# Memory cross-attention of a streaming encoder step: another order of its results, cached keys turned by VectorE

## The chip, the cores and the metric

The kernel runs on one core of a Trainium2 chip. The metric is the device time of one execution in microseconds. The kernel is one program in straight stages (norm, HGRN2 recurrence, differential attention, memory attention, merge, feed-forward, final norm) with hand-placed semaphores between the engines' instruction lists.

## The reference, cut to what matters

One encoder layer is computed for two groups of rows that share all weights: a prompt of 1024 rows and 8 running streams of 16 rows, 1152 rows in all. The change touches the memory cross-attention only:

```python
def _mem_kv(mem, g, w):                       # prompt: 256 memory rows, 4 heads of 256
    kv = (_rmsnorm(mem, g) @ w).reshape(B, M, 2, MEM_HEADS, MEM_DH)
    ...
def _mem_attention(q, mk, mv):                # both groups; the streams bring cached keys and values
    q = q.reshape(B, L, MEM_HEADS, MEM_DH)
    logits = jnp.einsum('blhd,bhmd->bhlm', q, mk.astype(q.dtype)).astype(jnp.float32) * (MEM_DH ** -0.5)
    p = jax.nn.softmax(logits, axis=-1).astype(q.dtype)
    return jnp.einsum('bhlm,bhmd->blhd', p, mv.astype(q.dtype)).reshape(B, L, MEM_HEADS * MEM_DH)
```

Per head there are: a query projection for all 1152 rows (two blocks of 128 columns), a key and a value projection of the 256 prompt memory rows (two blocks each), the prompt's scores, softmax and output, and the same for the 8 streams, each with its own cached 256x256 keys and values. Keys and values of the prompt are outputs of the kernel too.

## The kernel before

`mem_phase` (from L1413) does the four heads one after the other; heads 0 to 2 are turns of a loop, head 3 (`last`) is written out. Every weight product is made of three fp32r products (high part by high part, low by high, high by low). A weight block of 1024x128 is loaded by SyncE (`load_w`, L103), rounded to its high part by ScalarE (`round_w`, L109), and its low part is made by GpSimd (`rest_w`, L115); only then may TensorE use it (`w_parts`, L121). There are two places for a block, taken in turn, so the load of a block waits until the rest of the block two before it is made. All blocks go in one fixed sequence.

TensorE's results alternate between two groups of four PSUM banks. The list `loop_R` (L1446) names the results of a head in order; `take` waits until the group is free again, `ready` until the result is full, and `freed` gives it back. An engine does its part of each result in the order of its own list, so an instruction that waits holds all behind it on that engine.

Order of a head before: K0, K1 (keys, transposed), KR (keys as rows), S (prompt scores), V0, V1 (values, each of one weight block: for each of two row tiles 8 x 3 products of 128 columns), X, PT (turned probabilities), O0, O1 (prompt outputs), KTA, KTB (cached keys of four streams each, turned by TensorE in 16 transposes of 128x128, L1713, copied out by ScalarE and VectorE), SL (sample scores), PTS, Z, OS (sample outputs, turned inside the same result by way of `orow_r` and `orow_c`). The next head's query projection is cut into six pieces of 384 columns; each rides in the fourth bank of another result (`riders`, L1451), computed when that result is taken: on V1, X, O0, SL, PTS and Z.

SyncE's list of a head (L1465 to L1474): the first value block, the first query block, 8 loads each of cached keys and values of 256 KB (in alternation), then the second value block, the second query block and the next head's two key blocks. Before the loop, the prompt's memory rows are normed, turned (N0, N1) and split into high and low parts while the last query blocks of head 0 (Q0, Q1) are computed. The change also uses what the differential attention already does at L964 to L967 and L1216: there each load brings 32 partitions of cached keys in pieces of 128 bytes, and VectorE turns them in 32x32 blocks.

Of the kernel before, what the change touches and what calls it, by code (L numbers as in the profile page):

```python
# [1412 lines left out]
def mem_phase(g):  # L1413
# [18 lines left out]
    consts_in, cb = g.consts, g.cb  # L1432
    kc_in, vc_in, sq_r, root_r, scaled, mhi_r, mlo_r, zero_r, qp_r = (g.sem(n) for n in (
# [5 lines left out]
    orow_r, orow_c = g.sem("mem_sample_rows"), g.sem("mem_sample_rows_copied")  # L1439
    NW = 6  # L1440
    first = 2

    TK, TV, TQ = (first, first + 1), (first + 2, first + 4), (first + 3, first + 5)
    pre = Results(g, ["Q0", "Q1", "N0", "N1"])
    g.r += pre.n
    loop_R = Results(g, ["K0", "K1", "KR", "S", "V0", "V1", "X", "PT", "O0", "O1", "KTA", "KTB", "SL", "PTS", "Z", "OS"])  # L1446
    last_R = Results(g, [n for n in loop_R.k if n not in ("X", "Z")])
# [3 lines left out]
    riders = dict(zip(("V1", "X", "O0", "SL", "PTS", "Z"), [(n, c) for n in range(2) for c in range(NC)]))  # L1451

    with nc.Block() as block:
        @block.sync
        def _(sp):
# [9 lines left out]
            def head(i, following):  # L1465
                sp.wait_ge(g.full, i * loop_R.n + loop_R.base)
                for j in range(2):
                    g.load_w(sp, following[j], first + 2 + j, i, NW)
                for b in range(DEC_B):
                    for buf, src, landed in ((kc, "cache_mem_k", kc_in), (vc, "cache_mem_v", vc_in)):  # L1470
                        sp.dma_start(buf[:, b], g.x[src][0, b, ds(i, 1)].rearrange("h (t p) d -> p (h t) d", p=P))\
                            .then_inc(landed, 16)
                for j in range(2, len(following)):
                    g.load_w(sp, following[j], first + 2 + j, i, NW)  # L1474

            def wq(n, i):
                return g.w_in(W_MQ + n, i, 2)
            g.load_w(sp, wkv(0, 0, 0), first)
            g.load_w(sp, wkv(0, 1, 0), first + 1)
# [4 lines left out]
            head(MH - 1, (wkv(1, 0, MH - 1), wkv(1, 1, MH - 1), wb[:, :, 0:P], wb[:, :, P:2 * P]))  # L1484

        @block.scalar
        def _(act):
            act.wait_ge(consts_in, cb + 32)
# [5 lines left out]
            for n in range(2):  # L1494

                ps = pre.ready(act, f"Q{n}")
                pre.freed(act.activation(tiles(mq[:, n, :]), ps[:, 0:NC, 0:CW], ACT.Copy, scale=MD ** -0.5), f"Q{n}")
                g.round_w(act, first + n)
# [4 lines left out]
            for t in range(MT):  # L1503
                pre.wait_freed(act, f"N{t}")
                act.activation(mhi[:, :, t * P:(t + 1) * P], tmp[:, :, t * P:(t + 1) * P], ACT.Copy).then_inc(mhi_r, 1)
# [3 lines left out]
            def head(i, last=False):  # L1509
                R, r = (last_R, 0) if last else (loop_R, i)  # L1510

                def finish(n, ins):

                    if n in riders and not last:
                        t, c = riders[n]
                        ins = act.activation(mq[:, t, c * CW:(c + 1) * CW], g.psum[(R.base + R.k[n]) % 2][:, 3, 0:CW],
                                             ACT.Copy, scale=MD ** -0.5)
                    R.freed(ins, n)
                for n in range(2):
                    ps = R.ready(act, f"K{n}", r)  # L1520
                    finish(f"K{n}", act.activation(mk[:, n, :], ps[:, 0, 0:MEM], ACT.Copy))
                    g.round_w(act, first + 2 + n, i, NW)
# [7 lines left out]

                def values(n):
                    ps = R.ready(act, f"V{n}", r)
                    finish(f"V{n}", act.activation(mvr[:, :, n * P:(n + 1) * P],
                                                   ps[:, 0, 0:MT * P].rearrange("p (t n) -> p t n", t=MT), ACT.Copy))
# [3 lines left out]
                values(0)  # L1538
                g.round_w(act, first + 4, i, NW)
                values(1)  # L1540
                if last:
                    g.round_w(act, first + 5, i, NW)
                R.wait_freed(act, "V1", r)
                act.dma_start(g.o["mv_prompt"][0, 0, ds(i, 1)].rearrange("h (t p) d -> p (h t) d", p=P), mvr[:])\
                    .then_inc(out_mv, 16)
                if not last:
                    R.ready(act, "X", r)
                    finish("X", None)
                ps = R.ready(act, "PT", r)
                finish("PT", act.activation(flat(pt[:]), flat(ps), ACT.Copy))  # L1550
                act.wait_ge(out_y, i * 16 + 16)
                ps = R.ready(act, "O0", r)
                finish("O0", act.activation(yc[:, 0, 0:SEQ], flat(ps[:, 0:2, :]), ACT.Copy))
                if not last:
                    g.round_w(act, first + 5, i, NW)
                ps = R.ready(act, "O1", r)
                finish("O1", act.activation(yc[:, 1, 0:SEQ], flat(ps[:, 0:2, :]), ACT.Copy))
                if not last:
                    g.round_w(act, first + 6, i, NW)
                ps = R.ready(act, "KTA", r)  # L1560
                finish("KTA", act.activation(flat(pr[:]), flat(ps), ACT.Copy))
                ps = R.ready(act, "SL", r)
                act.wait_ge(s_shift_r, i + 1)
                finish("SL", act.activation(flat(ps_s[:]), ps[:, 0, :], ACT.Exp))
                ps = R.ready(act, "PTS", r)
                finish("PTS", act.activation(flat(pt_s[:]), ps[:, 0, :], ACT.Copy))
                act.wait_ge(orow_r, i + 1)
                act.activation(ps_s[:], g.psum[(R.base + R.k["OS"]) % 2][:, 0:2, 0:MD], ACT.Copy).then_inc(orow_c, 1)
                if not last:
                    R.ready(act, "Z", r)  # L1570
                    finish("Z", None)
                    g.round_w(act, first + 7, i, NW)
                ps = R.ready(act, "OS", r)
                finish("OS", act.activation(yc[:, :, SEQ:].rearrange("p c (b q) -> p c b q", q=DEC_S),
                                            ps[:, 2, :].rearrange("p (c b q) -> p c b q", c=2, q=32)[:, :, :, 0:DEC_S],
                                            ACT.Copy))
                R.wait_freed(act, "OS", r)
                act.dma_start(g.s["y_branch"][2, ds(i * 2, 2)].rearrange("a p n -> p a n"), yc[:]).then_inc(out_y, 16)
                if not last:
                    sample_queries()  # L1580
            with act.Fori(0, MH - 1) as i:
                head(i)
# [5 lines left out]
        def _(dve):  # L1588
# [6 lines left out]
            for t in range(MT):  # L1595
                dve.tensor_scalar(rows[:, t, :], rows[:, t, :], mx[:, t:t + 1], None, ALU.mult).then_inc(scaled, 1)
            for t in range(MT):
# [37 lines left out]
        def _(pool):  # L1635
            for n in range(2):
                g.rest_w(pool, first + n)
# [7 lines left out]
        def _(pe):  # L1645

            g.gemm_t(pe, pre.take(pe, "Q1"), g.w_parts(pe, 1), (g.hhi, g.hlo)).then_inc(g.full, 1)
            for t in range(MT):
                pe.wait_ge(scaled, t + 1)
                ps = pre.take(pe, f"N{t}")  # L1650
                for k in range(KT):
                    last = pe.transpose(ps[:, k // 4, (k % 4) * P:(k % 4 + 1) * P], rows[:, t, k * P:(k + 1) * P],
                                        g.ident[:])
# [915 lines left out]
```

## Time and profile before

| | |
|---|---|
| median of 3 runs | 3501.29 us (3499.95 to 3502.78) |
| profiled execution | 3512.02 us, its span 3510.2 us |
| mean granted TensorE clock | 0.959 |
| busy share of the span: TensorE, VectorE, ScalarE, GpSimd | 91%, 39%, 33%, 25% |
| memory attention, from the first key product to the store of its last output | 1867.25 to 2162.41 us |

The page's table of engines gives busy time over the whole span. The table of stretches gives the same for any stretch: here it is cut at the first key product of each head. A timeline row gives an instruction's start and its duration; a TensorE row's duration is longer than the distance to the next, since products are pipelined, so steps are read by their distance. The granted clock is a share of full speed.

### The profile page before, as it was taken

To read this page: it belongs to the slowest core of one execution; us is meant where nothing else is said; L and a number is where in the kernel's file an instruction comes from. 1 tells how busy PE (TensorE), PEld (TensorE's weight loads), DVE (VectorE), ACT (ScalarE), POOL (GpSimd) and SP (SyncE) were. 2 spreads that over 40 slices of the span, in tenths; PEclk is the share of its full clock that TensorE was granted. 3 is DMA by queue.
4 is the path that set the end of the run, shared out by engine and by line. 5 is a ranking of instruction groups with operands and counts; after the bars stand their busy time and mean duration, and the time that the engine had idled before them with its cause. 6 is when DMAs were issued, how large, how long until landed. Compare 5 with 4: busy or idle time off the path is not lost. (4 is left out here: it accounts for less than half of the span.)

```text
span 3510.2 us, 50173 instructions
## 1 busy us (share of the span) xinstructions
PE 3207.1 (91%) x19856; PEld 3035.2 (86%) x19856; DVE 1370.0 (39%) x1456; ACT 1141.0 (33%) x1591; POOL 889.6 (25%) x522
## 2 busy tenths in 40 slices
PE   6999999999939999988878997999989999999997
PEld 5999999999937778777668886999979999999996
DVE  6444444444224455444442113212124434444443
ACT  4333333343214444444433222101233222222222
POOL 3333323333111111111101121134333222322220
PEclk8999999999969999999989998999989999999998
DMA  3111212112167686688643335343212111111101
GB/s 110 44 57 37 69 50 62 57 37 69 52 130 133 122 144 119 132 140 148 105 100 117 103 121 196 116 142 100 70 37 73 36 48 42 42 42 42 36 24 65
DMA packets 624776, 295.69 MB, mean 84 GB/s; under 512 B 282356, under 2 KB 605460, under 8 KB 624704
## 3 DMA queue, kind: packets, MB, share of 16 engines
q1 hardware_dynamic: 621296, 287.46, 33.9%
q10 hardware_dynamic: 3408, 7.22, 0.6%
q8 instruction: 50, 0.82, 0.1%
q14 instruction: 22, 0.18, 0.0%
HBM read 240.23 MB, written 54.41 MB: 84 GB/s over the span
## 5 line engine op out<-in xcount | busy, mean ns | idle before, releaser
L118 POOL TENSOR_TENSOR weight_lo<-weight_stage,weight_hi 128x1024 fp32r<-128x1024 f32 x180 | 448.0, 2489 | 1606.4 <-ACT weight_hi L113 1606.4
L165 PE MATMUL group<-h_hi_part,weight_hi 128*128 128x384 f32 x1608 | 573.3, 357 | 67.1 <-DVE key_rows L628 37.3
L166 PE MATMUL group<-h_lo_part,weight_hi 128*128 128x384 f32 x1608 | 550.2, 342 | 0.0
L167 PE MATMUL group<-h_hi_part,weight_lo 128*128 128x384 f32 x1608 | 549.6, 342 | 0.0
L165 PEld LDWEIGHTS group<-h_hi_part,weight_hi 128*128 128x128 f32 x1608 | 310.4, 193 | 102.3 <-issue 62.2
L1769 PE MATMUL group<-act_hi_part,weight_hi 128*128 128x384 f32 x1056 | 360.5, 341 | 14.4 <-DVE act_lo_part L1998 9.3
L1770 PE MATMUL group<-act_lo_part,weight_hi 128*128 128x384 f32 x1056 | 359.4, 340 | 0.0
L1771 PE MATMUL group<-act_hi_part,weight_lo 128*128 128x384 f32 x1056 | 359.4, 340 | 0.0
L113 ACT ACTIVATE weight_hi<-weight_stage 128x1024 fp32r<-128x1024 f32 x180 | 190.8, 1061 | 417.1 <-PE group L2040 237.7
L166 PEld LDWEIGHTS group<-h_lo_part,weight_hi 128*128 128x128 f32 x1608 | 310.8, 193 | 2.8 <-issue 1.9
L167 PEld LDWEIGHTS group<-h_hi_part,weight_lo 128*128 128x128 f32 x1608 | 309.6, 193 | 0.0
L2038 PE MATMUL group<-act_hi_part,weight_hi 128*128 128x384 f32 x768 | 261.8, 341 | 11.4 <-DVE act_lo_part L1951 11.4
L2039 PE MATMUL group<-act_lo_part,weight_hi 128*128 128x384 f32 x768 | 260.9, 340 | 0.0
L2040 PE MATMUL group<-act_hi_part,weight_lo 128*128 128x384 f32 x768 | 260.8, 340 | 0.0
L1769 PEld LDWEIGHTS group<-act_hi_part,weight_hi 128*128 128x128 f32 x1056 | 199.2, 189 | 18.1 <-issue 9.9
L1770 PEld LDWEIGHTS group<-act_lo_part,weight_hi 128*128 128x128 f32 x1056 | 199.4, 189 | 0.0
L1771 PEld LDWEIGHTS group<-act_hi_part,weight_lo 128*128 128x128 f32 x1056 | 199.3, 189 | 0.0
L2290 DVE TENSOR_TENSOR residual<-residual,group 128x1152 f32<-128x1152 f32 x88 | 119.2, 1354 | 181.1 <-PE group L2379 181.1
L2377 PE MATMUL group<-ffn_hi_part,down_hi 128*128 128x384 f32 x528 | 178.5, 338 | 5.9 <-DVE ffn_lo_part L2285 5.9
L607 DVE TENSOR_TENSOR mixed<-decay,first_k 128x576 f32<-128x576 f32 (+1 forms) x56 | 68.4, 1221 | 283.6 <-PE group L748 160.1
L2378 PE MATMUL group<-ffn_lo_part,down_hi 128*128 128x384 f32 x528 | 178.2, 338 | 0.0
L2379 PE MATMUL group<-ffn_hi_part,down_lo 128*128 128x384 f32 x528 | 178.1, 337 | 0.0
(332 smaller groups left out, 5979.6 us busy)
## 6 DMA issues: line engine op xcount, KB each, us to landing
weight_stage<-in_w_in SPq DMA_DIRECT2D x88, 512.0 KB, 5.1
cached_v<-in_cache_diff_v SPq DMA_DIRECT2D x64, 512.0 KB, 6.9
cached_k<-in_cache_diff_k SPq DMA_DIRECT2D x224, 128.0 KB, 4.2
weight_stage<-in_w_up SPq DMA_DIRECT2D x44, 512.0 KB, 3.8
y_stage<-scratch_y_branch SPq DMA_DIRECT2D x24, 576.0 KB, 9.6
gate_in<-scratch_gates SPq DMA_DIRECT2D x24, 576.0 KB, 3.8
weight_stage<-in_w_branch SPq DMA_DIRECT2D x24, 512.0 KB, 4.4
down_stage<-in_w_down SPq DMA_DIRECT2D x22, 512.0 KB, 3.5
```

The lines of the kernel that those rows point to most:

```text
L113: act.activation(self.whi[:, n % 2, :], self.wst[:, n % 2, :], ACT.Copy).then_inc(self.w_hi, 1)
L118: pool.tensor_tensor(self.wlo[:, n % 2, :], self.wst[:, n % 2, :], self.whi[:, n % 2, :].bitcast(F32), ALU.subtract).then_inc(self.w_lo, 1)
L165: pe.matmul(out, wh[:, k, :], xh[:, k, cols], start=(k == 0), stop=False)
L166: pe.matmul(out, wh[:, k, :], xl[:, k, cols], start=False, stop=False)
L167: last = pe.matmul(out, wl[:, k, :], xh[:, k, cols], start=False, stop=(k == KT - 1))
L1769: pe.matmul(o, w[0][:, k, :], ahi[:, k, rows], start=(k == 0), stop=False)
L1770: pe.matmul(o, w[0][:, k, :], alo[:, k, rows], start=False, stop=False)
L1771: last = pe.matmul(o, w[1][:, k, :], ahi[:, k, rows], start=False, stop=(k == KT - 1))
L2038: pe.matmul(o, wh[:, k, :], ahi[:, k, cols], start=(k == 0 and open_sum), stop=False)
L2039: pe.matmul(o, wh[:, k, :], alo[:, k, cols], start=False, stop=False)
L2040: last = pe.matmul(o, wl[:, k, :], ahi[:, k, cols], start=False, stop=(k == KT - 1))
L2377: pe.matmul(o, dhi[:, f, cols], fhi[:, f, rows], start=(f == 0), stop=False)
```

## The change

A head's results stand in another order: SL, K0, K1, PTS, KR, S, V, OS, OT, PT, O0, O1, X, Y. The sample scores come first, the sample outputs after the values, the prompt's outputs late. V is one result: for each row tile of the memory the stationary operand meets both value weight blocks in one product of 256 columns, so that both blocks must be there. The turns of the sample outputs are a result of their own (OT). KTA and KTB are gone: VectorE turns the cached keys (`cached_kt`), four streams at a time, into the tiles of the prompt's probabilities and of their turn, for head 0 before the loop and for head i+1 at the end of its list of head i. The cached keys are therefore loaded in another layout, each load 32 partitions by 8 pieces of 128 bytes (`load_k`), 64 loads for a head.

SyncE's list is: the first head's key weights, all of head 0's cached keys and values; then per head the two value weights, a wait for this head's turned keys, the next head's cached keys, the two query weights, a wait for OS, the next head's cached values, the next head's key weights. The query pieces ride on OT, O0, O1 and Y, and X holds two by itself. Before the loop, N is one result, and the third piece of Q1 stands behind it.

```diff
-    TK, TV, TQ = (first, first + 1), (first + 2, first + 4), (first + 3, first + 5)
+    W_K, W_V, W_Q = (first, first + 1), (first + 2, first + 3), (first + 4, first + 5)
-    loop_R = Results(g, ["K0", "K1", "KR", "S", "V0", "V1", "X", "PT", "O0", "O1", "KTA", "KTB", "SL", "PTS", "Z", "OS"])
+    loop_R = Results(g, ["SL", "K0", "K1", "PTS", "KR", "S", "V", "OS", "OT", "PT", "O0", "O1", "X", "Y"])
-    riders = dict(zip(("V1", "X", "O0", "SL", "PTS", "Z"), [(n, c) for n in range(2) for c in range(NC)]))
+    riders = {"OT": (0, 2), "O0": (0, 0), "O1": (0, 1), "Y": (1, 1)}
+    pair = ((1, 2), (1, 0))
+    BLOCK = 32
+    KC_DMAS = DEC_B * 2 * (P // BLOCK)
...
@@ SyncE
-            def head(i, following):
-                sp.wait_ge(g.full, i * loop_R.n + loop_R.base)
-                for j in range(2):
-                    g.load_w(sp, following[j], first + 2 + j, i, NW)
-                for b in range(DEC_B):
-                    for buf, src, landed in ((kc, "cache_mem_k", kc_in), (vc, "cache_mem_v", vc_in)):
-                        sp.dma_start(buf[:, b], g.x[src][0, b, ds(i, 1)].rearrange("h (t p) d -> p (h t) d", p=P))\
-                            .then_inc(landed, 16)
-                for j in range(2, len(following)):
-                    g.load_w(sp, following[j], first + 2 + j, i, NW)
+            def load_k(i):
+                for b in range(DEC_B):
+                    blocks = g.x["cache_mem_k"][0, b, ds(i, 1)].rearrange("h (j r) d -> r (h j) d", r=BLOCK)
+                    for c in range(2):
+                        for q in range(P // BLOCK):
+                            sp.dma_start(kc[q * BLOCK:(q + 1) * BLOCK, b, c, :].rearrange("r (j n) -> r j n", n=BLOCK),
+                                         blocks[:, :, c * P + q * BLOCK:c * P + (q + 1) * BLOCK]).then_inc(kc_in, 16)
...
+            def head(i, following, last=False):
+                for n in range(2):
+                    g.load_w(sp, wkv(1, n, i), W_V[n], i, NW)
+                if not last:
+                    sp.wait_ge(kt_r, i * 2 + 2)
+                    load_k(i + 1)
+                for j, view in enumerate(following):
+                    if j == 2:
+                        sp.wait_ge(g.full, loop_R.full_value("OS", i))
+                        load_v(i + 1)
+                    g.load_w(sp, view, W_Q[0] + j, i, NW)
+            g.load_w(sp, wkv(0, 0, 0), W_K[0])
+            g.load_w(sp, wkv(0, 1, 0), W_K[1])
+            load_k(0)
+            load_v(0)
             with sp.Fori(0, MH - 1) as i:
-                head(i, (wkv(1, 0, i), wq(2, i), wkv(1, 1, i), wq(3, i), wkv(0, 0, i + 1), wkv(0, 1, i + 1)))
+                head(i, (wq(2, i), wq(3, i), wkv(0, 0, i + 1), wkv(0, 1, i + 1)))
...
@@ ScalarE, part of a head
+                ps = R.ready(act, "V", r)
+                finish("V", act.activation(mvr[:], ps[:, 0, :].rearrange("p (t n) -> p t n", t=MT), ACT.Copy))
+                for n in range(2):
+                    g.round_w(act, W_Q[n], i, NW)
+                R.wait_freed(act, "V", r)
...
@@ VectorE
+            def cached_kt(n, i, ahead):
+                dve.wait_ge(kc_in, i * (16 * KC_DMAS) + 16 * KC_DMAS * (ahead + 1))
+                if ahead:
+                    dve.wait_ge(g.full, loop_R.full_value(("PT", "O1")[n], i))
+                else:
+                    dve.wait_ge(mlo_r, 1)
+                dve.transpose(flat((pr, pt)[n][:]), kc[:, 4 * n:4 * n + 4].rearrange("p b c n -> p (b c n)"))\
+                    .then_inc(kt_r, 1)
...
@@ TensorE, start of a head
+                ps, _ = take("SL")
+                pe.wait_ge(qp_r, i + 1)
+                pe.wait_ge(kt_r, i * 2 + 2)
+                for n, kt in enumerate((pr, pt)):
...
@@ TensorE, values
-                for n in range(2):
-                    ps, _ = take(f"V{n}")
-                    w = g.w_parts(pe, TV[n] - (1 if last and n else 0), i, NW)
-                    g.gemm_rows(pe, ps, w, (mhi, mlo), MT).then_inc(g.full, 1)
+                ps, _ = take("V")
+                for n in range(2):
+                    g.w_parts(pe, W_V[n], i, NW)
+                wh, wl = (t[:].rearrange("p n (k c) -> p k n c", c=P) for t in (g.whi, g.wlo))
...
+                for t in range(MT):
+                    rows_t, o = slice(t * P, (t + 1) * P), ps[:, 0, t * MD:(t + 1) * MD].rearrange("p (n c) -> p n c", c=P)
+                    for k in range(KT):
+                        pe.matmul(o, mhi[:, k, rows_t], wh[:, k], start=(k == 0), stop=False)
+                        pe.matmul(o, mlo[:, k, rows_t], wh[:, k], start=False, stop=False)
+                        ins = pe.matmul(o, mhi[:, k, rows_t], wl[:, k], start=False, stop=(k == KT - 1))
```

## Rows read from the trace of the kernel before

**Rows 1.** the heads as stretches: PE, PEld, DVE, ACT, POOL busy, clock, DMA, GB/s
```profile
1867.25:1942.13 74.88, 71.19 (x460) 63.34 (x461) 15.53 (x11) 18.66 (x26) 11.83 (x5) 0.94 0.28 88
1942.13:2021.13 79.00, 72.44 (x460) 64.08 (x461) 14.60 (x11) 21.79 (x29) 14.20 (x6) 0.94 0.37 115
2021.13:2100.04 78.91, 72.47 (x461) 64.10 (x461) 14.60 (x11) 21.72 (x29) 14.77 (x6) 0.94 0.37 115
2100.04:2162.41 62.37, 50.76 (x316) 40.55 (x316) 14.60 (x11) 17.48 (x21) 12.21 (x5) 0.84 0.42 129
```

**Rows 2.** stretches of 5 us at the start of head 0
```profile
1865.00:1870.00 5.00, 2.75 (x13) 2.75 (x14) 1.22 (x1) 2.25 (x3) 0.00 (x0) 0.50 1.01 331
1870.00:1875.00 5.00, 5.00 (x31) 5.00 (x31) 0.00 (x0) 1.33 (x2) 0.82 (x1) 0.66 1.10 349
```

**Rows 3.** stretches, one for each step of TensorE
```profile
1896.42:1901.73 5.31, 5.31 (x49) 5.31 (x49) 0.00 (x1) 0.00 (x0) 0.00 (x0) 1.00 0.27 81
...
1907.61:1911.86 4.25, 4.25 (x27) 4.25 (x26) 0.00 (x0) 1.88 (x1) 0.00 (x0) 1.00 0.00 0
...
1911.86:1918.73 6.87, 6.87 (x17) 3.00 (x17) 0.00 (x0) 2.35 (x3) 0.81 (x1) 1.00 0.00 0
...
1918.73:1922.80 4.07, 3.66 (x34) 3.43 (x32) 0.38 (x1) 3.74 (x3) 3.38 (x2) 1.00 0.21 55
...
1942.13:1945.48 3.35, 3.11 (x24) 2.91 (x24) 0.00 (x0) 2.72 (x4) 2.40 (x1) 1.00 0.55 166
...
1949.56:1956.29 6.73, 6.73 (x35) 5.93 (x33) 0.00 (x0) 1.54 (x2) 2.69 (x2) 1.00 1.04 327
...
1927.16:1929.06 1.90, 1.90 (x33) 1.09 (x32) 0.00 (x0) 0.00 (x0) 0.00 (x0) 1.00 0.00 0
```

**Rows 4.** line L1216, VectorE's turns in the diff phase; ns min/median/max
```profile
L1216 DVE STREAM_TRANSPOSE probs<-cached_k x56: 1201/1203/1247, 1081.8 to 1811.1; 128x1024 f32<-128x1024 f32 x56
```

**Rows 5.** timeline of SyncE, loads with fixed addresses; start, duration
```profile
1007.80 0.43 SPq L936 DMA_DIRECT2D weights_t<-scratch_bias_row  x1
...
1012.53 0.43 SPq L936 DMA_DIRECT2D weights_t<-scratch_bias_row  x1
```

**Rows 6.** timeline of SyncE, loads in a loop: diff phase, then memory attention
```profile
1595.27 0.42 SPq L966 DMA_DIRECT2D cached_k<-in_cache_diff_k  x1
...
1595.88 0.42 SPq L966 DMA_DIRECT2D cached_k<-in_cache_diff_k  x1
...
1863.64 0.42 SPq L1471 DMA_DIRECT2D cached_mem_v<-in_cache_mem_v  x1
...
1864.24 0.37 SPq L1471 DMA_DIRECT2D cached_mem_k<-in_cache_mem_k  x1
...
1864.71 0.42 SPq L1471 DMA_DIRECT2D cached_mem_v<-in_cache_mem_v  x1
```

**Rows 7.** transfers: landing of line L966's loads, of weights, and a stretch
```profile
DMA to landing us min/median/max: 2.6/4.2/5.6
...
weight_stage<-in_w_in SPq DMA_DIRECT2D x88, 512.0 KB, 5.1
...
1600.00:1602.00 2.00, 2.00 (x22) 1.32 (x24) 0.00 (x0) 0.78 (x2) 0.00 (x0) 1.00 1.61 139
```

**Rows 8.** timeline of SyncE, the second key weight before the loop
```profile
1846.48 3.26 SPq L107 DMA_DIRECT2D weight_stage<-in_w_mem_kv  x1
```

**Rows 9.** timeline, a key weight's rounding, rest and first use
```profile
1941.90 1.05 ACT L113 ACTIVATE weight_hi<-weight_stage 128x1024 fp32r<-128x1024 f32 x1
...
1943.03 2.40 POOL L118 TENSOR_TENSOR weight_lo<-weight_stage,weight_hi 128x1024 fp32r<-128x1024 f32 x1 [19.69 <-ACT weight_hi L113]
...
1945.48 0.38 PE L150 MATMUL group<-mem_hi_part,weight_hi 128*128 128x256 f32 x1 [0.24 <-POOL weight_lo L118]
```

**Rows 10.** timeline of VectorE, softmax of the last head
```profile
2114.78 2.29 DVE L1612 TENSOR_REDUCE mem_row_max<-group 128x8 f32<-128x2048 f32 x1 [23.44 <-PE group L1679]
...
2123.95 2.29 DVE L1620 TENSOR_TENSOR mem_probs<-mem_probs,mem_row_sum 128x2048 f32<-128x2048 f32 x1
```

More of the change, by code:

```diff
@@ L1486, in _ @@
         @block.scalar
         def _(act):
+            ps = pre.ready(act, "Q0")
+            pre.freed(act.activation(tiles(mq[:, 0, :]), ps[:, 0:NC, 0:CW], ACT.Copy, scale=MD ** -0.5), "Q0")
+            g.round_w(act, W_K[0])
             act.wait_ge(consts_in, cb + 32)
@@ L1554, in head @@
[L1554 to L1577, printed above, removed]
+                for c in range(2):
+                    ps = R.ready(act, f"O{c}", r)
+                    finish(f"O{c}", act.activation(yc[:, c, 0:SEQ], flat(ps[:, 0:2, :]), ACT.Copy))
@@ L1578, in head @@
+                R.wait_freed(act, "O1", r)
                 act.dma_start(g.s["y_branch"][2, ds(i * 2, 2)].rearrange("a p n -> p a n"), yc[:]).then_inc(out_y, 16)
                 if not last:
+                    g.round_w(act, W_K[0] + NW, i, NW)
+                    ps = R.ready(act, "X", r)
+                    for n, (t, c) in enumerate(pair):
+                        ins = query(t, c, ps, 2 + n)
+                    R.freed(ins, "X")
+                    R.wait_freed(act, "X", r)
                     sample_queries()
+                    R.ready(act, "Y", r)
+                    finish("Y", None)
+                    g.round_w(act, W_K[1] + NW, i, NW)
@@ new lines, in head @@
+                if (g.w + W_V[0]) % 2:
+                    raise ValueError("the first value block stands in the first slot")
+                for t in range(MT):
[4 more added lines that the diff above has]
+                        ins = pe.matmul(o, mhi[:, k, rows_t], wl[:, k], start=False, stop=(k == KT - 1))
@@ L1742, in head @@
                                             vc[:, 4 * n + b, m, :], start=(m == 0), stop=(m == MT - 1))
[L1743 to L1746 removed]
+                ins.then_inc(g.full, 1)
+                ps, _ = take("OT")
+                R.wait_freed(pe, "OS", r)
                 for c in range(2):
                     for n in range(2):
[L1749 removed]
+                        ins = pe.transpose(ps[:, 0, (2 * c + n) * P:(2 * c + n + 1) * P],
                                            ps_s[:, n, c * P:(c + 1) * P], g.ident[:])
                 ins.then_inc(g.full, 1)
+                ps = flat(take("PT")[0]).rearrange("p (m q) -> p m q", m=MT)
+                pe.wait_ge(probs_r, i + 1)
+                for m in range(MT):
+                    for t in range(PT):
+                        ins = pe.transpose(ps[:, m, t * P:(t + 1) * P], pr[:, t, m * P:(m + 1) * P], g.ident[:])
+                ins.then_inc(g.full, 1)
+                pts = flat(pt[:]).rearrange("p (m q) -> p m q", m=MT)
+                for c in range(2):
+                    ps, _ = take(f"O{c}")
+                    if c == 0:
+                        R.wait_freed(pe, "PT", r)
+                    for a in range(2):
+                        for m in range(MT):
+                            ins = pe.matmul(ps[:, a, :], mvr[:, m, c * P:(c + 1) * P], pts[:, m, a * 512:(a + 1) * 512],
+                                             start=(m == 0), stop=(m == MT - 1))
+                    ins.then_inc(g.full, 1)
+                if not last:
+                    ps, _ = take("X")
+                    for n, (t, c) in enumerate(pair):
+                        ins = query(ps, 2 + n, t, c)
+                    ins.then_inc(g.full, 1)
+                    take("Y")[1].then_inc(g.full, 1)
             with pe.Fori(0, MH - 1) as i:
```

173 lines of the change are left out of this document (70 added, 103 removed).

## Prediction

> **What bounds the kernel now.** The table of engines on the page comes first: TensorE is busy 91% of the span and no other engine 40%, and the granted clock is near full nearly everywhere. The chain of waits ends in the last norm and never reaches the changed part, so I went to the table of stretches and cut the memory attention into its four heads. They last 74.9, 79.0, 78.9 and 62.4 us [rows 1]. Here too TensorE is the limit: its products leave a few us of gaps per head, and the last head, which computes no next query, is the one with most waiting (50.8 busy of 62.4). The reader should take two more things from the same view. After an idle TensorE the granted clock stands at 0.50, its lower level of 1.2 GHz, and comes back in the second 5 us [rows 2]: work resumed at 1867.25 and was slow until about 1873.75, which costs 6.5/2 = 3.3 us per cold start. And a step in a warm stretch has a fixed price: 48 products of 128 columns 5.31 us, 24 of 384 columns (one query piece) 4.25, the prompt's two outputs 6.87, the 32 turned keys 4.07, 24 products of 256 columns 3.35, the prompt scores 6.73 [rows 3].
>
> **The change, part by part.**
> *Values in one block.* 96 products of 128 columns (2 x 5.31 = 10.6 us) become 48 of 256 columns (2 x 3.35 = 6.7, or 6.0 without the small waits in that row) [rows 3]: 4 us saved per head.
> *Keys turned by VectorE.* 32 TensorE turns (4.07) and the two copies behind them go; VectorE turns two tiles of 128x2048. Its turn of 128x1024 takes 1.203 us [rows 4], so 2.4 each, 4.8 in all, lying beside TensorE work in the later heads but on the path before the first sample score.
> Together 8 us of TensorE per head leave. Whether the time leaves depends on what is late next, and that is SyncE's queue.
>
> *The loads that the turn needs.* VectorE turns only 32x32 blocks here, so the 128-row layout is made by the loads: 8 loads of 256 KB per head become 8 x 2 x 4 = 64 loads of 32 KB, all on SyncE. What does one issue cost? Ten intervals between 1007.80 and 1012.53, of loads of 8 and 64 KB with fixed addresses, are 0.473 us each [rows 5]. In a loop, where each load works out its own address, the same kind of 32-row load of the diff phase goes out 0.61 us after the one before; the present memory loads show 0.60 between a value and the next key load [rows 6]. So the price hangs on the instruction, not on its bytes. In the transfer itself such 128-byte pieces move at 139 GB/s [rows 7], 0.24 us for 32 KB, below either price: the issue limits. I take 0.473 outside the loop (64 x 0.473 = 30.3 us) and 0.605 in it (64 x 0.605 = 38.7). I take the second because every new load sits in the loop with an address of its own. Ends: 0.473 below, if the address work hid behind the issue; 0.66 above, if the transfers back up.
>
> The Trainium skill, page "DMA: Bandwidth & Descriptors", section "Bandwidth", says to gather transfers to 1 MiB or more and calls those under 64 KB dominated by descriptors; its fit in "Anatomy of one DMA" for the GpSimd path is 2.0 us plus bytes over 436 GB/s per transfer. If that 2.0 us were paid in turn, 64 loads would take an estimated 133 us. The row at 0.473 us per load disagrees: the fixed part overlaps from load to load, and only the last load shows it.
>
> *Start of the phase.* The sample scores now come first, so nothing of head 0 starts before all 64 loads and both turns. SyncE is held on the second weight load until 1846.48 + 3.26 = 1849.7 [rows 8]. Then 1849.7 + 30.3 = 1880.0, landing 2.6 (shortest of such loads) [rows 7] = 1882.6, turns 4.8, semaphores 0.1: 1887.5. Head 0 began at 1867.25: **+20.2**. The reordered norm and last query piece before it end near 1866 and are hidden in this. The value loads (8 x 0.61) and two value weights end at 1886 and are hidden too.
>
> *The queries' weights, moved behind the 64 loads.* In SyncE's new order of a head: two value weights, wait for the turned keys, 64 key loads of the next head, then the two query weights. ScalarE stands in its queue on the first query weight right after the value copy; behind it stand the value store, the copies OS and OT and PT, and TensorE stands before the first query piece. TensorE's own work ahead of that piece is scores 1.9, keys 6.7, turns and copies 1.7, prompt scores 6.7, values 6.0, sample outputs 1.9 = 24.9 us (sample scores and outputs are 16 products of 256 columns each, 1.90 us [rows 3]; 1.7 is the present head's turns of keys and sample probabilities with the wait for the key copy). The weight comes when? In head 0: 1887.5 + 38.7 = 1926.2 for the issue, 5.1 to landing [rows 7], then rounding 1.05, rest 2.40 and gaps, which took 1941.90 to 1945.48 = 3.6 [rows 9]: 1935.0. TensorE was ready at 1887.5 + 24.9 + 3.3 = 1915.7, so it waits 19 us; of the 8 us saved, all that lies ahead of this point only lengthens the wait. Behind it: six pieces 25.5, output turns 0.6, probability turns 1.7, prompt outputs 6.9 = 34.7, plus 3.3 at the low clock. Head 1 begins at 1973.0, was 1942.1.
>
> In heads 1 and 2 the queue starts later still: the second value weight waits for the second key weight's rest, 4.3 us into the head (query copy 0.5, then the chain of [rows 9] without its landing). Weight ready at 4.3 + 0.5 + 38.7 + 5.2 + 3.6 = 52.3 us into the head, against 25 for TensorE: a wait of 27 us. Period 52.3 + 34.7 + 3.3 = 90.3, against 79.0 and 78.9 [rows 1]: +11.3 twice. Head 3 begins at 2153.6, was 2100.0.
>
> *Last head.* No loads, no queries; this is where the savings count. Prompt scores end 17 us in; the softmax on VectorE and ScalarE took 2114.78 to 2126.24 = 11.5 us [rows 10] and covers values, sample outputs and OT; then turns 1.7, copy 1.9, outputs 6.9, copy 1.0 and gaps: 40.8 us, against 62.4 [rows 1]: **-21.6**. The phase ends at 2194.4 instead of 2162.4.
>
> **Sum**, against the profiled execution (3512.02 us, span 3510.2): +20.2 + 10.6 + 11.3 + 11.4 - 21.6 = +32. The median of the runs shown is 3501.29, 0.3% below the profiled one; I add the same 32 to it: 3533 us.
>
> **Rivals.**
> *Cheaper issue in the loop.* If SyncE hides the address work, the loop pays 0.47 (a present pair of loads that share an address [rows 6]) to 0.52. Each 0.01 us is 1.9 us over three heads: +6 to +16, 3507 to 3517. For: the pair exists. Against: each key load here has an address of its own, and loads of that kind show 0.60 and 0.61. Chance 0.16.
> *Faster than before.* If an issue is priced by what it moves, 32 KB costs the 0.24 us of [rows 7]: 15 us per head. Then head 0 starts at 1872.3, its query weight is ready before TensorE asks, and it ends at about 1935; heads 1 and 2 wait 4 us and last 65; the last ends at 2106, 56 us early: 3445 us. It decides from 0.44 us per load in the loop downward (32/192 below my 0.605). Against: no run of loads in the rows goes below 0.47. Chance 0.08.
> *Crowded queue.* 0.66 us per load and a start blocked 2 us longer: +32 + 10.6 + 2 = 3546. For: the diff phase's larger loads do back up. Against: a quarter of their bytes. Chance 0.09.
> *Fixed cost in turn.* 64 x 2.08 = 133 us per head, 103 more at the start and 94 more in each of three heads: some 3920 us. This is the page's fit read serially; the fixed-address row speaks against it. Chance 0.02.
>
> **How the numbers follow.** My forecast has 0.65, its own range 3519 to 3542 (last head 36 to 48, landing 3.9 to 5.6). The range 3507 to 3546 adds the two neighbours and leaves out the faster case, the serial one and tails. A measurement of this kernel can tell about 0.2%, 7 us, from no change. Faster by more than that: the faster rival and 0.01 of the cheap one, 0.09. Within: the lowest end of the cheap one, 0.05. Slower: 0.86.
>
> **What would show it.** Right: in the timeline of SyncE, 64 key loads 0.6 us apart in each of heads 0 to 2; the first product of head 0 near 1887; at the output turns of each of these heads an idle TensorE of 19 to 27 us, released by GpSimd's rest of the query weight, with the granted clock at 0.50 behind it; heads near 85, 90 and 90 us and a last one near 41. Wrong: loads under 0.45 us apart, no wait before the first query piece, or the value block at 256 columns taking 10 us as before.

## The result, and the profile after

The changed kernel takes 3522.03 us (median of 5 runs, 3519.04 to 3523.34), the kernel before 3501.29 us (3492.04 to 3503.28) beside it: ratio 1.0057, 95% interval 1.0044 to 1.0070, so 15 to 25 us slower. The profiled execution is a run of 3522.03 us with a span of 3520.4 us and a mean granted clock of 0.955. The page's TensorE row, by itself, reads like progress: 54 us less work than before (3207.1) in a longer span.

```profile
PE 3153.5 (90%) x19536; PEld 2983.0 (85%) x19536; DVE 1380.3 (39%) x1459; ACT 1132.6 (32%) x1582; POOL 889.9 (25%) x522
```

Where the span grew is seen in the table of stretches, cut at the first product of each head (now the sample scores) and at the last store. It answers to [rows 1]; the columns are the same.

```profile
1887.91:1968.96 81.05, 61.21 (x381) 52.47 (x381) 16.93 (x12) 18.29 (x24) 11.81 (x5) 0.87 0.51 128
1968.96:2050.24 81.28, 59.77 (x381) 52.30 (x380) 16.93 (x12) 19.84 (x26) 14.20 (x6) 0.87 0.44 111
2050.24:2131.60 81.36, 60.26 (x382) 52.78 (x381) 16.93 (x12) 19.84 (x26) 14.17 (x6) 0.87 0.44 111
2131.60:2178.27 46.67, 36.78 (x237) 27.59 (x236) 13.44 (x10) 14.82 (x18) 13.84 (x5) 0.89 0.15 46
```

The first head begins 20.7 us later than before; the three full heads last 6.2, 2.3 and 2.5 us longer although TensorE is busy 10 to 13 us less in each; the last head is 15.7 us shorter. Together the phase ends at 2178.27 instead of 2162.41, 15.9 us later. Behind it, in stages that the change leaves alone, this profiled execution takes 5.7 us less than that of the kernel before, so the two spans differ by 10.2 us only. The profiled execution before (3512.02 us) is itself longer than the timed runs of its kernel above.

The next view is the timeline of SyncE (start, duration of the row; a run of equal instructions is one row, and a wait between two of them lies inside it). It answers to [rows 5, 6 and 8].

```profile
1844.62 3.88 SPq L107 DMA_DIRECT2D weight_stage<-in_w_mem_kv  x2
1848.54 33.44 SPq L1476 DMA_DIRECT2D cached_mem_k<-in_cache_mem_k  x64
...
1889.01 36.31 SPq L1476 DMA_DIRECT2D cached_mem_k<-in_cache_mem_k  x64
1925.57 1.02 SPq L107 DMA_DIRECT2D weight_stage<-in_w_in  x2
...
1973.80 32.07 SPq L1476 DMA_DIRECT2D cached_mem_k<-in_cache_mem_k  x64
2006.12 1.02 SPq L107 DMA_DIRECT2D weight_stage<-in_w_in  x2
```

Read it from the bottom: 64 key loads, and only then the two query weights. In heads 1 and 2 a load in the loop costs 32.07/64 = 0.50 us; in head 0, where the first of them go out beside the value weights' transfers, 36.31/64 = 0.57. The view of that line alone gives the issue itself (ns, min/median/max), so about 0.18 us lies between two issues in the loop.

```profile
L1476 SPq DMA_DIRECT2D cached_mem_k<-in_cache_mem_k x256: 312/317/2215, 1848.5 to 2086.8; - x128
```

What these loads hold up is in the timelines of VectorE (the turns of head 0's cached keys) and of TensorE. In square brackets stands the idle time before a row and what ended it.

```profile
1883.35 2.31 DVE L1622 STREAM_TRANSPOSE mem_probs<-cached_mem_k 128x2048 f32<-128x2048 f32 x1 [16.11 <-DMA cached_mem_k<-in_cache_mem_k]
1885.58 2.27 DVE L1622 STREAM_TRANSPOSE mem_probs_t<-cached_mem_k 128x2048 f32<-128x2048 f32 x1
```

```profile
1887.91 1.94 PE L1704 MATMUL group<-mem_probs,mem_query_blocks 128*32 128x256 f32 x16 [22.80 <-DVE mem_probs_t L1622]
...
1933.34 0.69 PE L165 MATMUL group<-h_hi_part,weight_hi 128*128 128x384 f32 x1 [17.90 <-POOL weight_lo L118]
...
2014.15 0.69 PE L165 MATMUL group<-h_hi_part,weight_hi 128*128 128x384 f32 x1 [19.18 <-POOL weight_lo L118]
...
2095.03 0.69 PE L165 MATMUL group<-h_hi_part,weight_hi 128*128 128x384 f32 x1 [18.75 <-POOL weight_lo L118]
```

Two places, one cause: the first sample score of head 0 waits for turned keys, and the first query piece of each full head waits for the low part of a weight that was loaded behind the key loads. The granted clock in the middle of such a wait and behind it (stretches of 5 us, answering to [rows 2]) falls to the lower level, 1.2 GHz:

```profile
2005.00:2010.00 5.00, 0.00 (x0) 0.00 (x0) 0.00 (x0) 0.00 (x0) 0.00 (x0) 0.50 0.70 178
2010.00:2015.00 5.00, 0.84 (x3) 0.85 (x4) 0.00 (x0) 2.60 (x3) 3.25 (x2) 0.50 1.12 335
2015.00:2020.00 5.00, 5.00 (x22) 5.00 (x21) 0.00 (x0) 0.00 (x0) 1.43 (x1) 0.68 1.13 339
```

TensorE was idle from 1994.97 to 2014.15, and the first query piece then took 6.13 us instead of 4.25 [rows 3].

### The profile page after: what moved, and what is told of

It is laid out like the page before. It is cut to its first block and busy times, and to the rows that moved or that the text cites. A ratio compares the mean times of both kernels' runs of the same rounds, so it can differ in the third digit from the quotient of the medians.

```text
span 3520.4 us, 50038 instructions
## 1 busy us (share of the span) xinstructions
PE 3153.5 (90%) x19536; PEld 2983.0 (85%) x19536; DVE 1380.3 (39%) x1459; ACT 1132.6 (32%) x1582; POOL 889.9 (25%) x522
## 5 line engine op out<-in xcount | busy, mean ns | idle before, releaser
L165 PE MATMUL group<-h_hi_part,weight_hi 128*128 128x384 f32 x1632 | 582.3, 357 | 118.7 <-POOL weight_lo L118 55.8
L166 PE MATMUL group<-h_lo_part,weight_hi 128*128 128x384 f32 x1632 | 558.3, 342 | 0.0
L167 PE MATMUL group<-h_hi_part,weight_lo 128*128 128x384 f32 x1632 | 557.7, 342 | 0.0
```

What stands on the lines that cost most here:

```text
L165: pe.matmul(out, wh[:, k, :], xh[:, k, cols], start=(k == 0), stop=False)
L166: pe.matmul(out, wh[:, k, :], xl[:, k, cols], start=False, stop=False)
L167: last = pe.matmul(out, wl[:, k, :], xh[:, k, cols], start=False, stop=(k == KT - 1))
```

## Experiments

The theory: all of the loss is the 64 issues of a head standing in SyncE's queue ahead of two things, the first sample score and the query weights; TensorE's part of the change is a gain that these waits eat. The rivals: the loss lies in the new order of results or in the turns on VectorE; or it is the bytes and the small pieces that cost, not the count of issues.

### The query weights ahead of the key loads

```diff
                 for n in range(2):
                     g.load_w(sp, wkv(1, n, i), W_V[n], i, NW)
-                if not last:
-                    sp.wait_ge(kt_r, i * 2 + 2)
-                    load_k(i + 1)
                 for j, view in enumerate(following):
                     if j == 2:
+                        sp.wait_ge(kt_r, i * 2 + 2)
+                        load_k(i + 1)
                         sp.wait_ge(g.full, loop_R.full_value("OS", i))
```

> The changed kernel, with only SyncE's order altered: the two query weights are issued before the next head's 64 key loads. Theory A (the queue: query weights late behind 64 issues): TensorE's wait before the first query piece falls from 18 to 19 us to 2 or 3 (rounding and rest after the values), heads 0 to 2 last 62 to 64 us instead of 81, the late start (SL near 1888 us) stays; 3522 - 57 = 3465 us. Theory B (the wait only moves: key loads end later, so the turned keys or the next key weight come late): heads stay above 75 us, 3505 us or more.

Measured 3471.06 us (3468.3 to 3472.58; before 3501.89), ratio 0.9904 (0.9884 to 0.9924): faster than both kernels, and 6 us above what was expected. The wait of TensorE and its heads, in the timeline and the table of stretches:

```profile
1918.32 0.44 PE L165 MATMUL group<-h_hi_part,weight_hi 128*128 128x384 f32 x1 [1.85 <-POOL weight_lo L118]
...
1981.46 0.44 PE L165 MATMUL group<-h_hi_part,weight_hi 128*128 128x384 f32 x1 [1.85 <-POOL weight_lo L118]
```

```profile
1888.72:1953.99 65.27, 60.12 (x381) 51.31 (x381) 17.94 (x12) 18.07 (x25) 12.74 (x5) 0.97 0.60 151
1953.99:2017.26 63.27, 59.48 (x380) 52.04 (x381) 18.06 (x12) 19.29 (x26) 17.36 (x7) 0.97 0.59 151
```

The late start is still there (1888.72). The wait is 1.85 us in each of the three full heads, and they last 65.3, 63.3 and 62.0 us, 16 to 19 us less than with the change: the order of results and the turns on VectorE are not the loss. All 64 loads still go out, now behind the weights.

### The dose: 48 or 32 of the key loads ahead of the weights

```diff
-                    load_k(i + 1)
+                    load_k(i + 1, range(6))          # the other kernel: range(4)
                 for j, view in enumerate(following):
                     if j == 2:
+                        if not last:
+                            load_k(i + 1, range(6, DEC_B))
```

(`load_k` takes the streams as a range, eight loads for each.)

> The changed kernel with 48 of a head's 64 key loads ahead of its two query weights and 16 behind them. Theory A (the wait is the sum of the issues ahead of the weight, 0.50 us each): 16 x 0.50 = 8.0 us less in each head, so TensorE waits 11 us before the first query piece instead of 18 to 19, heads 0 to 2 last 73 us, and the time is 3522 - 24 = 3498 us. Rival B (any key loads ahead of the weight cost it the wait, because it lands behind transfers under way): the wait stays above 15 us and the time above 3510.

> The changed kernel with 32 of a head's 64 key loads ahead of its two query weights and 32 behind them. Theory A: 16 us less in each head, a wait of 3 us before the first query piece, heads of 65 to 66 us, 3522 - 48 = 3474 us, nearly all that the full move gave (3471). Rival B: a wait above 10 us and a time above 3495.

Measured, beside the same 3504.88 us of before: 48 ahead 3499.22 us (ratio 0.9987, 0.9974 to 1.0000), 32 ahead 3474.36 us (0.9904, 0.9884 to 0.9925). SyncE and TensorE with 48, then TensorE with 32:

```profile
1968.26 23.99 SPq L1476 DMA_DIRECT2D cached_mem_k<-in_cache_mem_k  x48
1992.50 1.02 SPq L107 DMA_DIRECT2D weight_stage<-in_w_in  x2
1993.70 8.91 SPq L1476 DMA_DIRECT2D cached_mem_k<-in_cache_mem_k  x16
```

```profile
2000.28 0.69 PE L165 MATMUL group<-h_hi_part,weight_hi 128*128 128x384 f32 x1 [10.56 <-POOL weight_lo L118]
```

```profile
1980.50 0.52 PE L165 MATMUL group<-h_hi_part,weight_hi 128*128 128x384 f32 x1 [2.80 <-POOL weight_lo L118]
```

With 64, 48, 32 and 0 loads ahead the wait in head 1 is 19.2, 10.6, 2.8 and 1.85 us: some 8 us for each 16 loads, 0.50 each, down to what the weight's rounding and rest cost anyway. Among loads of one shape the wait goes by the count of issues ahead. The rival that any loads ahead cost the whole wait is out.

### Half as many loads, of twice the size

One load brings both 128-column halves of a stream's 32 partitions (a view of four dimensions): 32 loads of 64 KB, the same bytes in the same 128-byte pieces. Once with the change's order, once with the query weights first.

```diff
-    KC_DMAS = DEC_B * 2 * (P // BLOCK)
+    KC_DMAS = DEC_B * (P // BLOCK)
...
-                    for c in range(2):
-                        for q in range(P // BLOCK):
-                            sp.dma_start(kc[q * BLOCK:(q + 1) * BLOCK, b, c, :]...)
+                    for q in range(P // BLOCK):
+                        sp.dma_start(kc[q * BLOCK:(q + 1) * BLOCK, b].rearrange("r c (j n) -> r c j n", n=BLOCK),
+                                     blocks[q]).then_inc(kc_in, 16)
```

> The changed kernel with the same bytes in the same 128-byte pieces, but 32 loads of 64 KB per head instead of 64 of 32 KB. Theory A (each issue has a price, whatever it moves): issue time halves to about 16 us per head, SL of head 0 near 1873 us (the norm is then as late), wait before the first query piece 3 to 5 us; 3522 - 15 - 45 = 3462 us. Theory B (the price goes with the pieces or bytes): loads 1.0 us apart, no change, 3522 us.

> Both: query weights ahead of the key loads, and 32 key loads of 64 KB per head. Theory A: start 15 us earlier and heads of 62 us: 3450 us, below both kernels. Theory B of the first run: 3490 or more; theory B of the second: as the first run, 3465.

Measured 3490.38 us (ratio 0.9960, 0.9946 to 0.9973) and 3460.33 us (0.9880, 0.9859 to 0.9901). The first lies between the two expectations, and the line of the loads says why:

```profile
L1475 SPq DMA_DIRECT2D cached_mem_k<-in_cache_mem_k x128: 582/582/2338, 1848.4 to 2055.9; - x128
```

An issue of this shape takes 0.582 us instead of 0.317, so 32 loads take 24.47 us in the loop, 0.76 each, and not 16. TensorE waits 11 us before the query piece and head 0 starts at 1878.97. So the count alone is not the price either. Nor are bytes or pieces alone: a 128 KB load of the diff phase has twice the pieces of this one and goes out 0.61 us after the one before [rows 6]. What is left in the view is its fourth dimension, by this comparison and not by a test of its own. In the second kernel the wait is 1.85 us, and the earlier start of head 0 (1879.24 against 1888.72) is nearly all it gains over the change of order alone: 10.7 us by the medians. It lies 10 us above its expectation, which had counted on issues of half the time.

### The same order, with 8 loads of rows

Each stream's keys in one load of 256 KB, as the kernel before has them; the sample group's result is then not the reference's.

```diff
-    KC_DMAS = DEC_B * 2 * (P // BLOCK)
+    KC_DMAS = DEC_B
...
-                    for c in range(2):
-                        for q in range(P // BLOCK):
-                            ...
+                    sp.dma_start(kc[:, b], g.x["cache_mem_k"][0, b, ds(i, 1)].rearrange("h (t p) d -> p (h t) d", p=P))\
+                        .then_inc(kc_in, 16)
```

> The changed kernel, order and VectorE's turns kept, but the cached keys loaded as before: 8 loads of 256 KB as rows, so what VectorE turns is not the layout the sample scores need and the sample group's result is not the reference's. Theory A (the 64 issues are the whole loss): the first sample score starts near 1872 us, behind the norm; the wait at the first query piece is 2 us; heads of 62 us: 3522 - 16 - 57 = 3449 us. Rival (the new order or VectorE's turns cost it): 3515 us or more.

Measured once: 3454.9 us.

```profile
1869.89 1.94 PE L1701 MATMUL group<-mem_probs,mem_query_blocks 128*32 128x256 f32 x16 [7.23 <-DVE mem_probs_t L1619]
...
1899.79 0.44 PE L165 MATMUL group<-h_hi_part,weight_hi 128*128 128x384 f32 x1 [1.85 <-POOL weight_lo L118]
```

Everything of the change but the 64 issues is in this kernel, the weights' late place in the queue too, and it is 67 us faster than the change. By the beginning of the last head it is 72 us ahead: 18.0 from the start (1887.91 against 1869.89), 54 from the three full heads (64.1, 61.9 and 63.6 us). At the end of the phase it is still 72.5 us ahead; 5 us go behind the phase, where the kernels do the same.

### The 64 loads in the kernel before

TensorE turned 128x128 tiles of rows there, so with this layout the sample group's result is not the reference's; the key loads alternate with the value loads as before.

```diff
-                    for buf, src, landed in ((kc, "cache_mem_k", kc_in), (vc, "cache_mem_v", vc_in)):
-                        sp.dma_start(...)
+                    for c in range(2):
+                        for q in range(P // 32):
+                            sp.dma_start(kc[q * 32:(q + 1) * 32, b, c, :]...)
+                    sp.dma_start(vc[:, b], ...)
...
-                pe.wait_ge(kc_in, i * 128 + 128)
+                pe.wait_ge(kc_in, i * 1024 + 1024)
```

> The kernel before, with nothing changed but the cached key loads: 64 of 32 KB per head in the 32-row layout in place of 8 of 256 KB. TensorE still turns them as if they were rows, so the sample group's result is not the reference's. Theory A: the second value weight stands behind 72 issues instead of 16, its rest comes near 50 us into a head instead of 28; TensorE waits 12 us more in head 0 and 21 us in heads 1 and 2: 3501 + 55 = 3556 us. Theory B (the new order or VectorE's turns cost the time, not the loads): 3501 us.

Measured once: 3590.94 us, 35 us more than the theory said. The waits of TensorE (us in all, times, longest):

```profile
PE group L177 <- POOL weight_lo L118: 62.5, 3, 24.2
...
PE group L1706 <- ACT mem_probs_t L1554: 17.4, 1, 17.4
```

The first row is what was expected (the second value weight behind the loads). The second was missed: in the last head the branch weight stands behind 72 issues as well, ScalarE waits for it in its list, and the copy that TensorE needs stands behind ScalarE. The loads cost more in the old order than in the new one: 89 us over the kernel before here, 67 over the kernel with 8 loads there, from one execution each of the two kernels that do not keep the reference's result.

### The value block alone, in the kernel before

Both kernels have one V result of 48 products of 256 columns (a small result W carries the query piece), the second with the query weights ahead of the 16 key and value loads.

```diff
-                    g.gemm_rows(pe, ps, w, (mhi, mlo), MT).then_inc(g.full, 1)
+                for t in range(MT):
+                    ...
+                        pe.matmul(o, mhi[:, k, rows_t], wh[:, k], start=(k == 0), stop=False)
+                        ...
-                for j in range(2):                   # the second kernel only
+                for j in range(4):
                     g.load_w(sp, following[j], first + 2 + j, i, NW)
```

> The kernel before with one part of the change: values as one block of 256 columns, so both value weights are loaded first and the first query weight takes the second value weight's old place, behind the 16 loads of cached keys and values. A result W holds the query piece that rode on V1. Theory A (a part is worth what the latest weight allows): the query weight is ready near 28 us into a head, as the second value weight was, so only 2 to 3 us per head are won, more in the last: 3490 us. Rival (the part is worth its TensorE time, 4.7 us per head, wherever the loads stand): 3482 us.

> As vblock_kv, with the two query weights issued ahead of the 16 loads of cached keys and values. Theory A: the query weight is now ready about 4.5 us after the values, 8 us per head are won, 5 in the last: 3471 us. Rival: no difference from vblock_kv, 3482 us.

Measured 3495.86 us (ratio 0.9977, 0.9963 to 0.9991) and 3488.9 us (0.9950, 0.9933 to 0.9966). The waits of TensorE for a query weight, in the first and in the second (in the kernel before, its waits for a weight's rest were 5.2 us in all, for the second value weight):

```profile
PE group L165 <- POOL weight_lo L118: 21.0, 3, 8.2
```

```profile
PE group L165 <- POOL weight_lo L118: 14.4, 3, 4.8
```

Heads 1 and 2 last 75.4 and 75.1 us in the first, 72.2 and 71.9 in the second, against 79.0 and 78.9 before: 3.7 us a head for the block, with the longer wait taken off, and 3.2 more for the order of the weights. Head 0 gains next to nothing (74.3 and 74.6 against 74.9). Neither kernel gets all that was expected (3490 and 3471 us), and in both the query weight is now what is late. In the first this is the change's own trouble, a size smaller. In the second no load stands ahead of the weight; there the 4.8 us are its rounding and its rest behind the copy of the values (in head 1 ScalarE begins the rounding at 1961.17, and GpSimd ends the rest at 1964.64).

### Head 0's loads on two queues

On the 32-load kernel with the weights first, ScalarE issues 12 of head 0's 32 key loads.

```diff
-            load_k(0)
+            load_k(0, range(5))
...
@@ ScalarE, after the copy of Q0
+            for b in range(5, DEC_B):
+                ...
+                for q in range(P // BLOCK):
+                    act.dma_start(kc[q * BLOCK:(q + 1) * BLOCK, b]...)
```

> e3_32 with 12 of head 0's 32 key loads issued on ScalarE's queue before its first weight rounding, 20 on SyncE's. Theory A (the start is bound by one queue's issues): keys land 6 to 8 us earlier, the first sample score starts near 1872 to 1874 us instead of 1879; 3460 - 6 = 3454 us. Rival (the transfer engines are the limit): start and time unchanged, 3460 us.

Measured 3457.85 us (ratio 0.9863, 0.9846 to 0.9879), the lowest time of the kernels that keep the reference's result, but not apart from 3460.33 beyond the spread of the runs, and head 0 starts at 1879.42 as before. ScalarE, then VectorE:

```profile
1844.00 14.37 ACTq L1510 DMA_DIRECT2D cached_mem_k<-in_cache_mem_k  x12
1858.42 1.06 ACT L113 ACTIVATE weight_hi<-weight_stage 128x1024 fp32r<-128x1024 f32 x1 [13.31 <-issue]
```

```profile
1872.45 2.29 DVE L1616 TENSOR_TENSOR mem_lo_part<-mem_probs_t,mem_hi_part 128x2048 fp32r<-128x2048 f32 x1 [2.04 <-ACT mem_hi_part L1520]
1874.86 2.31 DVE L1625 STREAM_TRANSPOSE mem_probs<-cached_mem_k 128x2048 f32<-128x2048 f32 x1
```

The turn starts without a wait behind the norm's last step: the loads had come, but ScalarE's 14.4 us of issues pushed the norm, which stands behind them in its list, to the same time. The expectation of an earlier start failed, by a cost on the engine that took the work.

## Why the prediction was right, and where a size was off

**Start of the phase: right.** Forecast 1887.5, measured 1887.91. SyncE came free at 1848.5 instead of 1849.7; the 64 issues took 33.4 us instead of 30.3 (the first ones go slower, while the key weights are under way, the later ones 0.49 apart instead of 0.473); the last landed 1.4 us after the queue's end instead of 2.6; the turns took 4.6 instead of 4.8.

**The query weights behind the loads: right in mechanism.** TensorE stands before the first query piece, released by GpSimd's rest of the weight. TensorE has done what lies ahead 27.5 us into head 0 (forecast 28.2 with the low clock) and 26.0 into heads 1 and 2 (25). In head 0 the weights' issue begins at 1925.57 (forecast 1926.2), and the wait is 17.9 us (19).

**The price of an issue in the loop: the mis-sized term.** The prediction took 0.605 us "because every new load sits in the loop with an address of its own"; measured is 0.50. The reason fails with the number. Here are two of the same loads before the loop, with fixed addresses, then two in the loop, and then two of the diff phase's larger loads behind its loop, in the kernel before:

```profile
1860.33 0.45 SPq L1476 DMA_DIRECT2D cached_mem_k<-in_cache_mem_k  x1
1860.82 0.45 SPq L1476 DMA_DIRECT2D cached_mem_k<-in_cache_mem_k  x1
...
1905.10 0.32 SPq L1476 DMA_DIRECT2D cached_mem_k<-in_cache_mem_k  x1
1905.60 0.32 SPq L1476 DMA_DIRECT2D cached_mem_k<-in_cache_mem_k  x1
```

```profile
1805.95 0.56 SPq L966 DMA_DIRECT2D cached_k<-in_cache_diff_k  x1
1806.56 0.56 SPq L966 DMA_DIRECT2D cached_k<-in_cache_diff_k  x1
```

The small loads go out 0.49 us apart with fixed addresses and 0.50 in the loop; the larger ones, with four times the pieces, 0.61 apart with fixed addresses as in their loop [rows 6]. So the loop's address adds next to nothing, and the 0.61 belongs to the larger load. In heads 1 and 2 the issue from the first key load to the query weight thus takes 32.3 us, not 38.7, and the weight is ready 45.2 and 44.8 us into the head, not 52.3: 6.4 us of that is the issue, 0.8 to 1.1 the landing and chain behind it. Waits are 19.2 and 18.8 us, not 27. This price is inside the band of the rival "cheaper issue in the loop" (0.47 to 0.52), whose reason, address work that hides, fits these rows better. Its highest time, +16 us, is what the profiled phase shows; the timed median lies 5 us above it. So of the two stories that differed by one price, the rival had the price and the forecast's own range the time.

**Behind the wait: 35.6 to 36.6 us** against 38.0 forecast. The low clock cost 1.4 to 2.4 us on the first piece, not 3.3.

**The last head: 46.7 us, not 40.8.** The prediction left out several small losses. Prompt scores waited 2.14 us for ScalarE, which rounds the second value weight ahead of their copies; the softmax took 12.6 us, not 11.5, with its last multiply 3.42 instead of the 2.29 of [rows 10]; and two steps of TensorE behind waits ran at the lower level of the clock, some 2 us each (from the start of the turns to their copy's end 5.6 instead of 3.6, of the outputs 9.9 instead of 7.9). The timelines of VectorE and TensorE, and the stretches:

```profile
2159.09 3.42 DVE L1640 TENSOR_TENSOR mem_probs<-mem_probs,mem_row_sum 128x2048 f32<-128x2048 f32 x1
```

```profile
2142.70 7.17 PE L1727 MATMUL group<-mem_kt,mem_q 128*128 128x256 f32 x32 [2.14 <-ACT sample_probs_t L1547]
...
2162.66 3.65 PE L1765 MATMUL group<-ident,mem_probs 128*128 128x128 f32 x16 [2.53 <-DVE mem_probs L1640]
...
2168.36 8.81 PE L1774 MATMUL group<-mem_probs_t,mem_v_rows 128*128 128x512 f32 x16 [2.06 <-ACT mem_probs_t L1573]
```

```profile
2160.00:2165.00 5.00, 2.47 (x13) 2.37 (x12) 2.51 (x1) 0.38 (x1) 4.72 (x2) 0.66 0.02 3
2165.00:2170.00 5.00, 2.94 (x9) 1.74 (x8) 0.00 (x0) 1.88 (x1) 0.00 (x0) 0.50 0.00 0
```

GpSimd makes the rests of two weights while that multiply runs (4.72 of 5 us busy). The other runs repeat the pattern. In heads 0 to 2 of the changed kernel GpSimd is idle then, and the multiply takes 2.29 us; with the query weights first a rest is under way when it starts, and the same multiply takes 3.42 in each of these heads. Head 0 of that kernel, GpSimd, then VectorE:

```profile
1915.92 6.76 POOL L118 TENSOR_TENSOR weight_lo<-weight_stage,weight_hi 128x1024 fp32r<-128x1024 f32 x2 [13.52 <-ACT weight_hi L113]
```

```profile
1917.00 3.42 DVE L1639 TENSOR_TENSOR mem_probs<-mem_probs,mem_row_sum 128x2048 f32<-128x2048 f32 x1
```

No run changed this alone, so what the two engines share stays open.

**The sum.** Forecast +32 us. Head 0 came out 4.4 us shorter, heads 1 and 2 9.0 and 8.9, the last 5.9 longer, the start 0.4 later: -16, so +16 in the profiled phase, and +15 to +25 in the timed runs. The cheaper issue makes up nearly all of the difference by size (2.1, 6.4 and 6.4 us); the shorter rest of the heads and the longer last head nearly cancel. That the time fell inside the forecast's range is in part luck: +16 alone would be 3517 us, just under its low end of 3519. The mechanism was right, and the direction does not hang on this.

**The values in one block: right.** 48 products start 0.12 us apart, 5.9 us in all (forecast 6.0 to 6.7), against 10.6 [rows 3]. "All that lies ahead of this point only lengthens the wait" agrees with the waits of 18 to 19 us that TensorE still has behind it. Where less stands in the queue the block is worth time: 3.7 us a head in the kernel before.

**The faster rival** named its condition well: with little time spent on issues the change is a gain (3454.9 us with 8 loads; the rival said 3445). The kernel gets there without cheaper issues, by placing them behind what is wanted first.

The Trainium skill, page "DMA: Bandwidth & Descriptors", section "Rules for kernel authors", says to coalesce many small transfers into a large one, since under 64 KB one pays mostly overhead. The runs agree in direction (8 loads 3454.9, 64 loads 3522.0 us) and show which overhead it is here: SyncE's time to issue. Size alone does not set it, since 32 loads of 64 KB cost 0.76 of the time of 64 of 32 KB, not half.

The same page, section "Issuing engines are not separate DMA queues", says that a second issuing engine saves only its sequencer's time, usually small beside the transfer. Here that time is what limits (0.50 us an issue, with the DMA engines 0.42 busy in the stretch 1986 to 2001), and giving a part to ScalarE still gained nothing, because ScalarE's own list had no room for it.

## What to carry to other kernels

Price a change of layout by the instructions that it puts into a queue, then ask which later load of that queue the busiest engine wants first, and put the many small loads behind it: the same 64 loads made each full head 16 to 19 us longer ahead of the query weights and cost it next to nothing behind them (62.0 to 65.3 us, with 8 loads 61.9 to 64.1), and with the weights first the kernel beats both (3471 us, 3460 with 32 loads). Take the price of an issue from loads with the same number of pieces and dimensions, not from loads that only share the loop. A saving on the busiest engine is worth nothing ahead of a wait with another cause.

## What the runs showed of the hardware

- The distance from one load to the next on SyncE, where nothing held it up, went by the load: 0.49 to 0.50 us for 32 partitions x 8 pieces of 128 bytes, 0.61 for 32 partitions x 32 pieces (up to 1.0 later in a burst of 12), 0.76 in the loop and 0.67 before it for four dimensions with 2 x 8 pieces. The issue itself was shorter in the loop than with fixed addresses (0.32 against 0.45 us for the first kind), and the pause behind it longer (0.18 against 0.04), so the issue's duration alone is no price.
- With two queues issuing such loads at once SyncE slowed down: its 20 took 19.4 us, where the first 20 take 14.2 when it issues all 32 alone. ScalarE's 12 took 14.4 us (1.20 each; no run has them alone).
- VectorE's turn of 128x2048 elements in the changed kernel took 2.27 to 2.31 us, 1.9 times that of 128x1024 [rows 4].
- Products of 256 columns started 0.12 us apart, those of 128 columns 0.11: in these three-part products the wider moving block was almost free.
